# A hybrid decoder block on eight cores: GLU weights behind the first tiles, GLU blocks between tiles, and two duties moved to other engines

### What is the reference?

```python
h = rms_norm(x, g_pre_mix)                       # x: 16384 x 1024
q, k, v, glu_in, z_ga, z_gc = split(h @ w_in)
y_attn = dilated_attention_mixer(q, k, v, ...)   # 24 heads, three dilations
u, gate = split(glu_in + b_glu)                  # 1024 channels each
u = u * sigmoid(gate)
u = depthwise_causal_conv(u, w_dw, width=31) + b_dw
y_conv = silu(layer_norm(u)) @ w_conv_out + b_conv_out
merged = sigmoid(z_ga) * y_attn + sigmoid(z_gc) * y_conv
x = x + rms_norm(merged @ w_mix_out)
x = x + rms_norm(swiglu_ffn(rms_norm(x)))
```

### What was edited?

Six things change, all in the first stage.

1. GLU weights have three buffers instead of two. Weights 0, 1 and 2 are asked for behind powers 1, 3 and 5; the others wait for the block three before.
2. The own tiles and the GLU blocks 0 and 1 follow a new order, `own_order`, which TensorE, ScalarE and VectorE share: tiles 0 to 5, then one `glu` and two tiles by turns, up to tile 16; then what is left of the GLU.
3. ScalarE squares four tiles ahead instead of three and loads its function table with a small activation before the first tile; VectorE scales two tiles ahead instead of one. GpSimd's powers are two tiles further on accordingly.
4. SP asks for tiles up to 21. Tiles 22 to 31 are asked for by ScalarE: load n + 5 behind the evacuation of tile n, in the loop over halo tiles.
5. The taps of blocks 0 and 1 are asked for behind load 11 instead of load 17.
6. The banded matrices of block 0 are built by GpSimd, behind power 18 and ahead of the request for weights 3. VectorE builds one block's matrices in block 2 instead of two.

```diff
-        self.wg = [A.alloc("wglu%d" % i, [128, 2, 1024], BF16) for i in range(2)]
+        self.wg = [A.alloc("wglu%d" % i, [128, 2, 1024], BF16) for i in range(3)]
...
+    def own_order(self):
+        out = [("t", n) for n in range(6)]
+        n = 6
+        for tt in range(4):
+            for c in (0, 1):
+                out.append(("g", c, tt))
+                for k in range(2):
+                    if n < 17:
+                        out.append(("t", n))
+                        n += 1
+        return out + [("g", 0, -1), ("g", 1, -1)]
...
+    def pA_load(self, e, n):
+        tk = self.tk
+        if n >= 6:
+            e.wait_ge(*tk.at("xs", n - 6))
+        src = self.x_own[n * 128:(n + 1) * 128, :] if n < 16 else self.x_halo[(31 - n) * 128:(32 - n) * 128, :]
+        e.dma_start(out=self.xin[n % 6][:, :], in_=src).then_inc(*tk.dma_nth("xin", n % 6, n // 6, n))
...
         for n in range(6, 22):
-            load(n)
-            if n == 17:
+            self.pA_load(e, n)
+            if n == 11:
                 taps(0)
                 taps(1)
         spread(0)
-        load(22)
-        load(23)
         spread(1)
...
-        for n in range(24, 27):
-            load(n)
         taps(2)
         spread(2)
         store(0)
-        for n in range(27, 31):
-            load(n)
         taps(3)
         spread(3)
         store(1)
-        load(31)
...
         def load_wg(c):
-            if c >= 2:
-                e.wait_ge(*tk.at("glu", c - 2, -1))
+            if c >= 3:
+                e.wait_ge(*tk.at("glu", c - 3, -1))
...
-        load_wg(0)
-        load_wg(1)
...
-        for n in range(17):
+        for n in range(19):
             power(n)
-        load_wg(2)
+            if n in (1, 3, 5):
+                load_wg(n // 2)
+        e.wait_ge(*tk.at("mask", 2))
+        for q in range(4):
+            self.pA_weights(e, 0, q)
         load_wg(3)
         for u in range(2):
             e.dma_start(out=self.wq[u][:, :, :], in_=self.w_qkv[weight_row(u)]).then_inc(*tk.dma("wq", u, u))
         for c in range(2, KC):
-            if 2 < c < KC - 1:
-                load_wg(c + 1)
+            if c + 2 < KC:
+                load_wg(c + 2)
             for tt in range(4):
-                if self.halo_tile(c, tt) is not None:
-                    power(self.halo_tile(c, tt))
+                n = self.halo_tile(c, tt)
+                if n is not None and n + 2 < 32:
+                    power(n + 2)
...
@@ pA_scalar @@
+        e.activation(out=self.junk[0][:, 0:1], in_=self.one[:, 0:1], func=AF.Square).then_inc(*tk.inc("table"))
...
+        for step in self.own_order():
+            if step[0] == "t":
+                square(step[1] + 4)
+                evac(step[1])
+            else:
+                gate(step[1], step[2])
         e.wait_ge(*tk.at("bdw"))
         for c in range(2, KC):
             for tt in (0, 1, 2, 3, -1):
                 gate(c, tt)
                 n = self.halo_tile(c, tt)
                 if n is not None:
-                    square(n + 3)
+                    square(n + 4)
                     evac(n)
+                    if n + 5 < 32:
+                        self.pA_load(e, n + 5)
             conv_evac(c - 2)
...
@@ pA_vector @@
         scale(0)
-        for n in range(16):
-            scale(n + 1)
-            evac(n)
...
+        scale(1)
+        for step in self.own_order():
+            if step[0] == "t":
+                scale(step[1] + 2)
+                evac(step[1])
+            else:
+                glu(step[1], step[2])
...
                 if n is not None:
-                    scale(n + 1)
+                    scale(n + 2)
                     evac(n)
                 if tt >= 0:
-                    if c == 2:
-                        weights(0, tt)
-                    weights(c - 1, tt)
+                    self.pA_weights(e, c - 1, tt)
```

More of the change, by code:

```diff
@@ L357, in halo_tile @@
         return n if c >= 2 and tt >= 0 and n < 32 else None
+    def pA_load(self, e, n):
[4 more added lines that the diff above has]
+        e.dma_start(out=self.xin[n % 6][:, :], in_=src).then_inc(*tk.dma_nth("xin", n % 6, n // 6, n))
     def pA_sync(self, e):
         tk = self.tk
-        def load(n):
-            if n >= 6:
-                e.wait_ge(*tk.at("xs", n - 6))
-            src = self.x_own[n * 128:(n + 1) * 128, :] if n < 16 else self.x_halo[(31 - n) * 128:(32 - n) * 128, :]
-            e.dma_start(out=self.xin[n % 6][:, :], in_=src).then_inc(*tk.dma("xin", n % 6, n))
         def taps(c):
@@ L537, in pA_tensor @@
         e.wait_ge(*tk.at("identb"))
-        for g in range(4):
-            for n in range(4 * g, 4 * g + 4):
-                transposes(n)
-            glu(0, g)
-            glu(1, g)
-        transposes(16)
-        glu(0, -1)
-        glu(1, -1)
+        for step in self.own_order():
+            if step[0] == "t":
+                transposes(step[1])
+            else:
+                glu(step[1], step[2])
         for c in range(2, KC):
@@ L595, in conv_evac @@
                              bias=self.bdw[:, m:m + 1]).then_inc(*tk.inc("cv", c, q))
-        for n in range(3):
+        e.wait_ge(*tk.at("one"))
+        e.activation(out=self.junk[0][:, 0:1], in_=self.one[:, 0:1], func=AF.Square).then_inc(*tk.inc("table"))
+        e.wait_ge(*tk.at("table"))
+        for n in range(4):
             square(n)
-        for n in range(16):
-            square(n + 3)
-            evac(n)
-            if n % 4 == 3:
-                gate(0, n // 4)
-                gate(1, n // 4)
-        square(19)
-        evac(16)
-        gate(0, -1)
-        gate(1, -1)
+        for step in self.own_order():
[4 more added lines that the diff above has]
+                gate(step[1], step[2])
         e.wait_ge(*tk.at("bdw"))
@@ L621, in pA_scalar, with pA_weights @@
         e.activation(out=self.mean_s[:, :], in_=self.bank[7][0:64, :], func=AF.Identity).then_inc(*tk.inc("mean"))
+    def pA_weights(self, e, c, q):
+        tk = self.tk
+        if c >= 2 and q == 0:
+            e.wait_ge(*tk.at("conv", c - 2, 3))
+        if q == 0:
+            e.wait_ge(*tk.at("wtap", c))
+        w = NM * NPH
+        e.tensor_tensor(out=self.wcv[c % 2][:, q * NM:(q + 1) * NM, :].rearrange("p a (r k) -> p (a r) k", k=32),
+                        in0=self.wtap[c % 2][:, q * w:(q + 1) * w].unsqueeze(2).broadcast_to([128, w, 32]),
+                        in1=self.mask[:, :].unsqueeze(1).broadcast_to([128, w, 32]),
+                        op=ALU.mult).then_inc(*tk.number("wcv", (c, q), "wcvp" if c == 0 else "wcv", 1))
     def pA_vector(self, e):
@@ L662, in glu @@
             ins.then_inc(*tk.inc("u", c, tt))
-        def weights(c, q):
-            if c >= 2 and q == 0:
-                e.wait_ge(*tk.at("conv", c - 2, 3))
-            if q == 0:
-                e.wait_ge(*tk.at("wtap", c))
-            w = NM * NPH
-            e.tensor_tensor(out=self.wcv[c % 2][:, q * NM:(q + 1) * NM, :].rearrange("p a (r k) -> p (a r) k", k=32),
-                            in0=self.wtap[c % 2][:, q * w:(q + 1) * w].unsqueeze(2).broadcast_to([128, w, 32]),
-                            in1=self.mask[:, :].unsqueeze(1).broadcast_to([128, w, 32]),
-                            op=ALU.mult).then_inc(*tk.inc("wcv", c, q))
         def squares(c):
@@ L684, in pA_vector @@
         e.memset(self.nhalf[:, :], -0.5).then_inc(*tk.inc("nhalf"))
-        e.memset(self.one[:, :], 1.0)
+        e.memset(self.one[:, :], 1.0).then_inc(*tk.inc("one"))
         e.memset(self.smean[:, :], 0.0).then_inc(*tk.inc("sm0"))
@@ L701, in pA_vector @@
         scale(0)
-        for n in range(16):
-            scale(n + 1)
-            evac(n)
-            if n % 4 == 3:
-                glu(0, n // 4)
-                glu(1, n // 4)
-        scale(17)
-        glu(0, -1)
-        glu(1, -1)
+        scale(1)
+        for step in self.own_order():
+            if step[0] == "t":
+                scale(step[1] + 2)
+                evac(step[1])
+            else:
+                glu(step[1], step[2])
         e.wait_ge(*tk.at("mask", 2))
```

13 lines of the change are left out of this document (9 added, 4 removed).

### What did one profiled run look like?

How to read it: one execution, slowest core, us unless ns; L and a number is a source line. 1 busy time by engine, 2 the same in 40 slices (tenths; PEclk the granted TensorE clock), 3 DMA queues, 4 the chain that set the end, 5 groups by cost and what they waited for, 6 DMA issues and landing times.

```text
span 1528.7 us, 25997 instructions; the slowest of 8 cores (1516.0 to 1528.7 us)
## 1 busy us (share of the span) xinstructions
PE 1392.5 (91%) x9128; PEld 725.1 (47%) x9128; DVE 664.7 (43%) x968; ACT 555.2 (36%) x1048; POOL 281.3 (18%) x382
## 2 busy tenths in 40 slices
PE   3658799999999999999959999979999999999997
PEld 1323344456575565565524444434444444444443
DVE  3426474415647647647744444466111133211122
ACT  3433232225757757757542212153111222111111
POOL 2321110003514605514000000032110111000000
PEclk9779799999999999999969999999999999999999
DMA  7366432221412422401392310350984311444111
GB/s 193 115 120 173 127 98 79 80 41 31 92 43 54 90 53 59 115 21 58 99 230 41 71 28 14 91 158 7 159 152 69 70 55 56 79 73 82 29 56 56
DMA packets 47486, 126.72 MB, mean 83 GB/s; under 512 B 4856, under 2 KB 22264, under 8 KB 46976
## 3 DMA queue, kind: packets, MB, share of 16 engines
q0 software_dynamic: 12384, 51.91, 20.5%
q1 hardware_dynamic: 34976, 73.15, 14.3%
HBM read 154.32 MB, written 22.63 MB: 116 GB/s over the span
## 4 chain that ended last, share of the span: by engine, by line
PE 70%; issue 3%; DMA 2%; ACT 2%; DVE 2%; POOL 0%; DVEq 0%; SPq 0%; ACTq 0%; POOLq 0%
PE ps L318 55%; PE ps L1496 10%; DMA sT<-sn_d 2%; PE ps L975 2%; PE ps L953 2%; DVE tmp L1144 1%; ACT P L1045 1%; PE ps L1402 0%; ACT lnd L1063 0%; DVE t L1361 0%; DVE xs L1394 0%; DVE acc L1111 0%; ACT junk L1346 0%; ACT rb L1068 0%; ACT qT L1015 0%
## 5 line engine op out<-in xcount | busy, mean ns | idle before, releaser
L318 PE MATMUL ps<-h2T,wf 128*128 128x512 bf16 x1408 | 304.2, 379 | 1.9 <-ACT h2T L1409 1.9
L318 PEld LDWEIGHTS ps<-h2T,wf 128*128 128x128 bf16 x1408 | 137.7, 98 | 167.9 <-issue 2.0
L318 PE MATMUL ps<-hT_own,wq 128*128 128x512 bf16 x768 | 183.9, 388 | 6.2 <-PEq L264 3.0
L1535 DVE TENSOR_TENSOR aT<-sgf,ps 128x512 bf16<-128x512 f32 x88 | 60.5, 688 | 236.3 <-PE ps L318 236.3
L1496 PE MATMUL ps<-wf,aT 128*128 128x512 bf16 x704 | 153.4, 379 | 0.0
L1144 DVE SCALAR_TENSOR_TENSOR tmp<-ps,bias 128x256 f32<-128x256 f32 (+3 forms) x296 | 135.1, 498 | 39.7 <-PE ps L953 29.9
L318 PE MATMUL ps<-hT_own,wglu 128*128 128x512 bf16 (+1 forms) x640 | 131.9, 364 | 15.8 <-DMA wglu<-w_glu 6.4
L1509 ACT ACTIVATE sgf<-ps 128x512 f32<-128x512 f32 x88 | 52.5, 597 | 246.6 <-PE ps L318 246.6
L1045 ACT ACTIVATE P<-tmp 128x256 bf16<-128x256 f32 (+2 forms) x256 | 107.6, 465 | 83.8 <-DVE tmp L1144 80.5
L318 PE MATMUL ps<-hT_own,wgt 128*128 128x512 bf16 x512 | 117.0, 382 | 0.0
L318 PEld LDWEIGHTS ps<-hT_own,wq 128*128 128x128 bf16 x768 | 70.4, 99 | 94.1 <-issue 20.4
(11 more groups left out here) (116 smaller groups left out, 1615.5 us busy)
## 6 DMA issues: line engine op xcount, KB each, us to landing
wf<-w_f POOLq DMA_DIRECT2D x55, 512.0 KB, 5.5
wq<-w_qkv POOLq DMA_DIRECT2D x12, 768.0 KB, 8.9
xin<-x_own SPq DMA_DIRECT2D x16, 512.0 KB, 5.9
xin<-x_halo SPq DMA_DIRECT2D x16, 512.0 KB, 8.3
x<-x_own SPq DMA_DIRECT2D x16, 512.0 KB, 21.7
y<-x SPq DMA_DIRECT2D x16, 512.0 KB, 2.7
bias<-bias SPq DMA_DIRECT2D x12, 512.0 KB, 8.2
u_d<-uT SPq DMA_DIRECT2D x8, 520.0 KB, 3.1
```

The source lines that it names most:

```text
L318: ins = e.matmul(out, l, r, start=(start and i == 0), stop=(stop and i == len(pairs) - 1))
L1535: e.tensor_tensor(out=self.aT[:, j, qq * 512:(qq + 1) * 512], in0=self.sgf[n % 2][:, :], in1=self.bank[self.p6_pair(n) + 1][:, :], op=ALU. ...
```

### How long did it take before?

| | us |
|---|---|
| median of 3 runs (1528.4 to 1532.31) | 1529.83 |
| the profiled execution | 1530.26 |
| its span, slowest core (core 5) | 1528.7 |
| spans of the eight cores | 1516.0 to 1528.7 |
| end of the first stage on core 5 | 307.7 |

### Did it help?

New time over old: 0.9758, so faster.

| | before | after |
|---|---|---|
| median, us | 1529.44 | 1493.22 (1491.36 to 1494.37) |
| ratio to before, 95% interval | | 0.9758 (0.9745 to 0.977) |
| the profiled execution, us | 1530.26 | 1493.94 |
| its span, slowest core | 1528.7 (core 5) | 1492.4 (core 0) |
| first GLU of block 2 | 101.8 | 71.7 |

The change takes 36 us off; 47.9 were forecast, so the time lies 11 us above the forecast and inside the range. All of it is in the first stage, whose end comes 36.0 us sooner.

The account below looks back on a forecast made before the run. Order and waits in the first stage bind, no engine being full where TensorE idles. Gains 33.4 + 6.44 + 29.3 = 69.2, less 13.3 + 6.3 + 1.0 + 0.7 = 21.3, give 47.9: 1482 us, 8-in-10 range 1459 to 1508.

Parts of the forecast that it names:

- The start: First GLU block, weights behind tiles 1, 3 and 5: tile 6 lands near 22, block starts at 26, no gain.
- The own tiles: Two tiles, one GLU block by turns: end at 62.0 us where before it was 95.4, gain 33.4.
- The cycle of 4.5 us: Own tiles: one GLU block and two tiles take 4.5 us; five cycles take 22.5.
- the rival in which the own tiles run at the pace of loads: Own tiles: squares hold gates and evacuations behind loads; 6 us a cycle, 1492; unlikely, counted within the forecast's 0.52.
- The third weight buffer: Ahead of block 2: TensorE's wait of 6.44 us for GLU weights goes.
- The matrices by GpSimd: Block 0's four products, 2.9 us each on GpSimd, end at 66, needed near 82; VectorE is relieved in block 2.
- The wait of transpose 18 for power(19): End of own tiles: power(19) stands behind GpSimd's products and weight requests; loss 0.7 us, bounds 0 and 12.
- The prediction's 0 for this: Scales 17 and 18 beside GpSimd's products: taken to lose 0, bounds 0 to 5.8 us.
- Copying u out: Ahead of block 2: wq issued some 3 us behind the copy of u(0), which had made VectorE wait 12.20 us.
- Halo loads by ScalarE: Blocks 2 to 4: old waits go, loads one step ahead cost 13.3, 6.3 and 1.0 us; landings 6.5, then 4.5.
- the 10.9 at the third convolution: Block 2: TensorE stalls 10.9 us for late halo loads at landings of 6.5 us; with 2.4 more, 13.3.
- The slower rival: Halo loads on ScalarE's queue still take 12 us to land, decisive from 11.3: 1536 us; chance 0.04.

Follow-up runs that it names:

- the weights-first kernel: GLU weights 0 and 1 asked for at GpSimd's very start, weights 2 still behind power 5, against the changed kernel: 1491.98 us, 0.9757 of before.
- The order undone: Own tiles back to four tiles and then both GLU blocks, all else as in the changed kernel: 1518.25 us, 0.993 of before.
- the experiment: Banded matrices of block 0 built by VectorE in block 2 again, not by GpSimd, against the changed kernel: 1488.47 us, 0.9735 of before.
- wq late: The two wq asked for in block 5 instead of ahead of block 2, against the changed kernel: 1484.17 us, 0.9717 of before.
- all late: Changed kernel with wq and bias tables in block 5, halo loads two tiles sooner, GLU weights 2 behind power 15: 1473.07 us, 0.9644 of before.
- the copy first: Changed kernel, but GpSimd does powers 19 and 20 and holds weights 3, wq and weights 4 until u(0) is copied out: 1497.21 us, 0.9795 of before.
- the copy free: All late, but GpSimd waits for the copy of u(0) before weights 3, and weights 4 move a place later: 1476.29 us, 0.9657 of before.

### Why was the prediction right, and where its 11 us went?

*The start* was forecast at 26 and came at 27.1; tile 6 was to land near 22 and was squared at 22.70. Its order gains nothing, as forecast and as the weights-first kernel shows.

*The own tiles* failed by 9.9 us: their end was put at 62.0 and lies at 71.9. Along the planned ends of the GLU blocks this splits so: the first block ends at 32.8 against 31.1 (+1.7); the next two at 39.4 and 46.7 against 35.6 and 40.1 (+4.9 more); the next three keep the planned cycle (51.1, 56.0, 60.4 against 44.6, 49.1, 53.6: +0.2); tile 16's block adds 1.1; and a wait of 2.02 stands at the end. The cycle of 4.5 us was right, then, but not from the first one on. The step that failed is that the sum followed the loads only up to tile 6. ScalarE's timeline of the changed kernel has what came after:

```profile
22.70 1.06 ACT L580 ACTIVATE junkp<-xin 128x1024 bf16<-128x1024 f32 x1 [1.30 <-DMA xin<-x_own]
...
28.68 1.06 ACT L580 ACTIVATE junkp<-xin 128x1024 bf16<-128x1024 f32 x1 [3.93 <-DMA xin<-x_own]
...
32.68 1.06 ACT L580 ACTIVATE junkp<-xin 128x1024 bf16<-128x1024 f32 x1 [2.85 <-DMA xin<-x_own]
...
36.49 1.06 ACT L580 ACTIVATE junkp<-xin 128x1024 bf16<-128x1024 f32 x1 [1.74 <-DMA xin<-x_own]
...
37.54 0.67 ACT L599 ACTIVATE sg<-ps,vecT 128x512 f32<-128x512 f32 x1
```

Tiles 7, 8 and 9 come 4 to 6 us apart, and the first gate, free since 32.8, stands in order behind their squares until 37.54. The windows of these two stretches show no room left in the DMA engines (last two columns):

```profile
2.00:20.00 18.00, 2.02 (x16) 1.55 (x16) 4.69 (x11) 7.10 (x13) 5.12 (x10) 1.00 0.95 244
20.00:38.00 18.00, 12.62 (x75) 7.08 (x76) 8.23 (x8) 8.18 (x14) 7.44 (x14) 1.00 1.00 240
```

That is the mechanism of the rival in which the own tiles run at the pace of loads, but for two cycles and not for all. Its 1492 met the time by chance. The prices were low too: from 2 to 38 us the hardware queue moved 7.14 MB in 68.8% of 36 us, 3.5 us a MB, and the software queue 1.57 MB in 29.0%, 6.6 us a MB, against the 3.2 and 5.8 of the earlier trace rows.

```profile
q1 hardware_dynamic: 2565, 7.14, 68.8%
q0 software_dynamic: 432, 1.57, 29.0%
```

With them ten tiles, the gains, three weights and the taps (5.9 MB and 1.57 MB) need 31 us from 2 on: 33, where the working had the third weight as free; tile 9 was squared at 36.49. The 2.02 at the end is a term that was missing: three GLU pieces in a row have two slots in PSUM. The order undone confirms the size of what remained: 26 us come from the order. The prediction called itself wrong if the own tiles needed over 45 us from the first block; they took 44.8 where it had planned 36, so it held by little.

*The third weight buffer* gave its 6.44.

*The matrices by GpSimd* cost 2.12 us each and one of them 3.10 (forecast 2.9; the row of this line in the changed kernel, which answers the products in the earlier trace rows, has the least, the median and the most in ns).

```profile
L648 POOL TENSOR_TENSOR wcv<-wtap,mask x4: 2121/2125/3101, 60.9 to 68.1; 128x1152 bf16<-128x1152 f32 x4
```

They began at 60.88 instead of 53, since the powers ran with the late own tiles, and ended at 70.2, 4 us later than planned. The wait of transpose 18 for power(19) is not to be seen: it lies beneath the copy of u. Scale 18 began during the first product and took 1.71 instead of 1.28, and the second product 3.10; on core 1 the scale began together with a product and took 3.21:

```profile
62.45 3.21 DVE L664 SCALAR_TENSOR_TENSOR xsp<-xin,stat,gbc 128x1024 bf16<-128x1024 f32 x1
```

So the scale lost 0.43 on the one core and 1.93, nearly a whole product, on the other, and the product behind it 0.98 on both: each lost about what was left of the other's instruction when it began. The prediction's 0 for this was wrong in size, inside its bounds, and it cost nothing that can be seen. The trace agrees with the rule of the Trainium skill that the prediction weighed ("SBUF — State Buffer", section "Who interferes with whom"), by which the second of two such instructions blocks. No gain came of the edit, as the experiment shows.

*Copying u out* failed. The forecast had wq asked for 3 us behind the copy. The own tiles ended 9.9 us late and GpSimd's products only 4, so their order turned round: wq at 70.83, the copy at 71.53. That step had bet on 3 us between two chains whose errors differ by more. Price: the 13.71 above, of which TensorE waited 8.87. Of the 11.1 us that the copy takes above 2.8 at the mean of the cores, wq late takes off 4.9 (9.0 are left); the rest goes with weights 3 and 4: 6 to 11 us of copy are left in all late, and 2.8 where these are held back too. But the order alone would not have saved the forecast: the copy first has the planned order, wq behind a copy of 2.9 us, and its block 2 took 46.0 us, longer than the 40.0 of the changed kernel. What the step left out is the reading back of u beside these weights, for which the sum has no term.

*Halo loads by ScalarE.* The mechanism was right. Issue to landing was 12.4 us for the first load of block 2, which was beside wq, and then 5.1 to 8.5, against the forecast's 6.5 and 4.5 (changed kernel, tiles asked for from 73 to 145):

```profile
DMA to landing us min/median/max: 5.1/6.7/12.4
```

Block 3 was forecast at 32.5 and took 34.7: 6.85 of waiting at the third convolution, which then took 3.61 instead of 2.1. The longer landings were in part offset, since ScalarE sent a request out as its square began (121.81, beside the square at 121.63) and not behind it. In block 2 the 10.9 at the third convolution came out as 1.57: the wait for the copy held TensorE first, and the loads landed beneath it. Block 2 as a whole, 39.3 in the forecast and 40.4 in the trace (71.9 to 112.4), was right for the wrong reason. Block 4 took 26.7; 27.2 were forecast.

The slower rival, landings of 11.3 and more throughout, was wrong but for that one load. Behind SP's stores they had been 11.7 to 13.4. In the changed kernel itself the 72 KB of taps that SP asked for at 131.44, behind its stores, took 12.5 us to land, and the 512 KB that ScalarE asked for at 129.25 took 8.4; ScalarE's tiles have a queue of their own in the trace (q10, beside SP's q1). The strict reading of "DMA: Bandwidth & Descriptors" in the Trainium skill (section "Issuing engines are not separate DMA queues"), by which a second issuing engine would save the issue time only, doesn't fit these landings.

No run takes away the third weight buffer or the halo loads by ScalarE alone; their shares are read from the waits in the traces.

In sum: own tiles 9.9 short, blocks 2 and 3 gaining 5.7 instead of 9.0, so 3.3 short; block 4 and what follows 1.4 better: 11.8, and 47.9 less 36.3 is 11.6. The direction and most of the size came from reading the own tiles' order right; what the forecast lacked is the DMA engines as a resource that is full from 2 to 38 us (shares of 0.95 and 1.00) and nearly so again from 71 to 87 (0.91).

### What carries over to other kernels?

Follow the loads of a start through to the last tile that the full engines delay, with everything that shares them, and ask for nothing in that time that is needed later: later requests for what is used late and sooner ones for the halo gave 17 us on top of this change. A transfer in a dependent chain (u out, u back) must be looked at with what is asked for in the microseconds around it; freeing one link moves the wait to the next. When a forecast hangs on which of two requests comes first by a few us, price both orders.

### What did the runs show of the hardware?

- The copy of u, 520 KB, took 2.7 to 3.4 us in the copy free, with no weights beside it, and 15.2 in the changed kernel with 2.6 MB of software weights asked for around it, some five times as long. During it the software queue had 73% of the engines' time and the copy's queue 9% (changed kernel, 71.5 to 86.7):

```profile
q0 software_dynamic: 336, 1.61, 73.0%
q1 hardware_dynamic: 144, 0.53, 9.3%
```

- The same requests at nearly the same times gave one core a block 2 of 27 us and another 39 in one execution (the copy free). The difference goes by neighbouring cores, 0 and 1 to 6 and 7, of which one is 7 to 18 us longer in each execution; its cause stays open.
- A product of 128x1152 with two inputs took GpSimd 2.12 us, 1.6 times VectorE's 1.35; where it met VectorE's scale of 1.28, each lost about the rest of the other's instruction: products of 3.10, scales of 1.71 and 3.21.
